# Rows of decay sums and betas brought to all partitions by a DRAM scratch tensor instead of one-hot products

## The chip, the cores and the metric

The kernel runs on one core of one Trainium2 chip. The metric is the device time of one execution in microseconds (us). Engines are named as in the profile: PE (TensorE, with PEld for its weight loads), DVE (VectorE), ACT (ScalarE), POOL (GpSimd) and SP (SyncE, which here only issues DMAs). PEq, ACTq, SPq and so on are the queues of the engines: register, wait and DMA-issuing instructions.

## The reference

One inference step of a one-layer decoder trunk over 256 prompt tokens and 8 sample tokens (264 columns in all, `T`): a gated delta rule with 8 heads beside a Conformer convolution branch, both merged by gates, then a mixture of 32 experts (top 4) with 403 MB of weights, then a per-layer input. The change lies in the gated delta rule:

```python
beta = jax.nn.sigmoid(beta_raw)                                  # (B, L, H)
g = -jnp.exp(a_log) * jax.nn.softplus(a_raw + dt_bias)
gc = jnp.cumsum(gcn, axis=-1)                                    # within a chunk
decay = jnp.exp(jnp.where(tril, gc[..., :, None] - gc[..., None, :], -jnp.inf))
kb = kc * bc[..., None]
a_mat = jnp.where(strict, jnp.einsum("bhncd,bhnsd->bhncs", kb, kc) * decay, 0.0)
...
w = jnp.einsum("bhncs,bhnsd->bhncd", t_inv, kb * jnp.exp(gc)[..., None])
qg = qc * jnp.exp(gc)[..., None]
```

Queries and keys lie in SBUF with the 128 channels of a head on the partitions and the tokens along the columns. beta and the sums of the decay (`gc`) belong to a token and a head, so as rows they lie on 8 partitions, one for each head, and every product with a key or a query wants a row on all 128 partitions.

## The kernel before

**Stages.** First come the input projections: 56 blocks of 128 columns, eight k-steps each (L1012), whose weights SP loads in 28 chunks of 1 MB into a ring of three slots (L660). Between the blocks, by a hand-written timetable, run the gated delta rule for four pairs of heads, the convolution of the Conformer branch and small early steps. Then follow the two branch outputs and the output projection (L1059, L1093), the router, and 16 groups of two experts each (L1205 up, L1252 down), whose 1 MB weight chunks SP loads (L616) as slots come free; the first 21 chunks may be loaded before the first group. At the end stands the per-layer gate (L1327).

**The timetable.** Each block is cut into three slots; every engine walks the same list and takes its own part of each entry. `GDN_STARTS` sets the slots at which the pairs g = 0 to 3 begin (28, 61, 94, 127), and `GDN_PLAN` lists the steps of a pair by slot. Pair g begins 33 slots after pair g - 1, so the last steps of a pair (`o`, `osq`, `onorm`, `oexp`, `ofin`) overlap the first of the next. In one slot the earlier pair's step comes first. An engine never goes ahead in its own list.

**The steps that matter, in order.** `nsq`: ACT squares queries and keys (L1477), after the state load of the pair (L1470, L1381). `norm`: PE sums the squares (L855), ACT takes logarithms from the banks (L1459). `nexp`: ACT's exponentials of the norms (L1496). `bcast`: PE multiplies the 8 rows of `gcF` and `betaT` (both in `rows8`) by a one-hot weight `sel8[:, h, :]` (L863), so that a bank holds one row on all 128 partitions: `bcg0`, `bcg1` for the decay sums and `bcb0`, `bcb1` for the betas of the pair's two heads. `decay`: DVE subtracts from the bank and clips (L1870, four 128x128 pieces into `dec`); ACT takes the exponential of the bank into `eg` (L1509, once for each head, behind that head's differences) and of `dec` (L1510). `nrm`: DVE scales queries and keys (L1858, L1859), multiplies keys by the beta bank into `kb` (L1862) and keeps the sample tokens' betas (L1863); POOL makes `kbg` and `qg` with `eg` (L2340, L2341). Later `mask`, `scores` (PE L834 by way of `products4`, DVE L1879 to L1883), `tokens` (PE L840, ACT L1516) and the triangular inverse.

**Banks.** Projection block n fills bank n % 2 and first waits until block n - 2 was emptied by ACT (L1594 to L1600 for q, k, v; L1582 and L1588 for the convolution's two halves; L1609 for gates) or by DVE after ACT (L2007 for z). The steps of the gated delta rule take banks 2 to 5 in turn. `wait_drained` and `to_drain` are these waits.

**Semaphores and tiles reused.** `eg` lies in `pair_space` and is one buffer for all pairs; `qg` belongs to one of two work spaces (`work[g % 2]`). `more_loaded` are 12 semaphores of which the last three are used only in the passes behind `pe.If(most > CAP)` (L1301).

Of the kernel before, what the change touches and what calls it, by code (L numbers as in the profile page):

```python
# [25 lines left out]
P = 128  # L26
# [96 lines left out]
def proj_of(what, i):  # L123
# [3 lines left out]

GDN_STARTS = [28, 61, 94, 127]

GDN_PLAN = [["nsq"], [], ["norm"], ["nexp", "bcast"], ["decay"], ["nrm"], [], ["mask"], ["scores"], ["tokens"], ["t1"],  # L130
# [3 lines left out]

GDN_JOBS = {"norm": ["n0", "n1", "n2", "n3"], "bcast": ["bcg0", "bcb0", "bcg1", "bcb1"],
            "scores": ["AT", "QK"], "tokens": ["kt", "vt"], "t1": ["T1"], "onorm": ["on0", "on1"]}
GDN_JOBS.update({x: [] for x in ("nsq", "nexp", "nrm", "decay", "mask", "store0", "store1", "osq", "oexp", "ofin",
                                "sc0", "sc1", "sc2", "sc3")})
SAMPLE_STEPS = {"kpre": ("kpre", 0), "kap": ("kap", 0), "skq": ("skq", 0), "ob": ("ob", 0), "kv0": ("kv", 0), "kv1": ("kv", 1)}
# [81 lines left out]
def build(nc, a, out):  # L221
    with ExitStack() as ctx:
# [64 lines left out]
        gbuf, ubuf, gsig = (carve(big, (NTB + i) * D, D) for i in range(3))  # L287
        b_stage = carve(big, (NTB + 1) * D, 2 * D)[0:2 * NE, :]

        xT = sbuf("xT", [P, KD, T])  # L290
        outputs = sbuf("outputs", [P, (H + 5) * T])
        oT = carve(outputs, 0, H, T)
# [39 lines left out]
        ident = sbuf("ident", [P, P])  # L332
        ones = sbuf("ones", [P, P])
        late = sbuf("late", [P, CHUNK_COLS])
        sel8 = carve(late, 0, H, P)[0:H]
        eye4 = sbuf("eye4", [P, NE])
        eye2 = eye4[0:2 * NE, :]
        eye_order = sbuf("eye_order", [2 * NE, NE])
# [398 lines left out]
        def _(pe):  # L737
# [105 lines left out]
            def gdn_step(g, step):  # L843
                def name(x):
                    return f"{x}.{g}"
# [5 lines left out]
                elif step == "norm":  # L851
                    pe.wait_ge(s["nsq"], g + 1)
                    for i in range(4):
                        b = to_fill(pe, name(f"n{i}"))
                        fill_done(name(f"n{i}"), mm(b[:, 0:T], ones[:], nsq[:, i, :], start=True, stop=True))  # L855
                elif step == "bcast":
                    pe.wait_ge(s["gcF_ready"], 1)
                    wait_drained(pe, "gcf")
                    wait_drained(pe, "ba")
                    for j in range(2):  # L860
                        for x, src in (("bcg", gcF), ("bcb", betaT)):
                            b = to_fill(pe, name(f"{x}{j}"))
                            fill_done(name(f"{x}{j}"), mm(b[:, 0:T], sel8[:, 2 * g + j, :], src, start=True, stop=True))  # L863
                elif step == "scores":
                    pe.wait_ge(s["nrm"], 2 * (g + 1))
                    pe.wait_ge(s["kb_ready"], 2 * (g + 1))
# [433 lines left out]
            group(first, loaded, None, GROUPS - 1, EVEN, False, True, True)  # L1300
            with pe.If(most > CAP):  # L1301
                last_scatter(first, GROUPS)
                extra_fills = [landings[x] for x in EXTRA_NAMES] + [0] * (RING - len(EXTRA_NAMES))
                with pe.Fori(1, PASSES) as j:
                    pe.wait_ge(more["pass_go"], j)
                    base = (j - 1) * GROUPS
                    gather(more, base)
                    group(more, more_loaded, extra_fills, base, EVEN, True, False)
                    with pe.Fori(1, GROUPS - 1) as n:
                        group(more, more_loaded, extra_fills, base + n, EVEN, False, False)  # L1310
                    end = base + (GROUPS - 1)
                    group(more, more_loaded, extra_fills, end, EVEN, False, True)
                    last_scatter(more, base + GROUPS)
# [57 lines left out]
        def _(act):  # L1371
# [33 lines left out]
            def early_step(name):  # L1405

                if name == "par0":
                    out_of(nc.scalar.copy(par[:], to_drain(act, "par0")[:, 0:45]), "par0")
                elif name == "par1":
                    b = to_drain(act, "par1")  # L1410
                    for t in range(4):
                        i = nc.scalar.copy(wconv[:, t, :].rearrange("p (g k j) -> p k g j", g=4, k=3),
                                           b[:, 24 * t:24 * (t + 1)].rearrange("p (k g j) -> p k g j", k=3, g=4))
                    out_of(i, "par1")
                elif name == "par2":
                    out_of(nc.scalar.copy(wdw[:].rearrange("p t b -> p (t b)"), to_drain(act, "par2")[:, 0:CK * CB]), "par2")
                elif name[0] == "x" and name[2] == "0":
                    t = int(name[1])
                    w = P if t < 2 else TS
                    b = to_drain(act, name)  # L1420
                    out_of(nc.scalar.copy(xT[:, 0:4, t * P:t * P + w], b[:, 0:4 * w].rearrange("p (k t) -> p k t", k=4)), name)
                elif name == "pT":
                    b = to_drain(act, name)
                    out_of(nc.scalar.copy(pT[:, :, 0:TP], b[:].rearrange("p (k t) -> p k t", k=2)), name)
                elif name == "pTs":
                    b = to_drain(act, name)
                    out_of(nc.scalar.copy(pT[:, :, TP:T], b[:, 0:2 * TS].rearrange("p (k t) -> p k t", k=2)), name)
                elif name == "ba":
                    b = to_drain(act, name)
                    tell(A(betaT, b[0:H, 0:T], ACT.Sigmoid))  # L1430
                    out_of(nc.scalar.copy(tmp8, b[32:32 + H, 0:T]), name)
                elif name == "sp":
                    act.wait_ge(s["params_loaded"], 16 * PARAM_DMAS)
                    tell(A(small8[:, 2:3], small8[:, 0:1], ACT.Exp))
                    act.wait_ge(s["sp_in"], 1)
                    tell(A(tmp8b, tmp8b, ACT.Exp), "e1_ready")
                elif name == "ln":
                    act.wait_ge(s["gates_in"], 1)
                    tell(A(tmp8b, tmp8b, ACT.Ln), "ln_ready")
                elif name == "gbt":  # L1440
                    out_of(nc.scalar.copy(gbt[:].rearrange("p i h -> p (i h)"), to_drain(act, "gbt")[:, 0:4 * H]), "gbt")
                elif name == "esc":
                    act.wait_ge(s["esc_in"], 1)
                    tell(A(esc[:], esc[:], ACT.Exp))
# [12 lines left out]
            def log(dst, name, scale):  # L1457
                b = to_drain(act, name)
                out_of(A(dst, b[:, 0:T], ACT.Ln, bias=eps[:, 0:1], scale=scale), name)  # L1459

            def gdn_step(g, step):
                def name(x):
                    return f"{x}.{g}"
# [7 lines left out]
                if step == "nsq":  # L1471
                    act.wait_ge(s["qkv_ready"], 6 * (g + 1))
                    act.wait_ge(s["sample_ready"], g + 1)
                    if g >= 2:
                        wait_drained(act, f"s2.{g - 2}")
                        wait_drained(act, f"o.{g - 2}")
                    tell(A(nsq[:], qkvT[:, 6 * g:6 * g + 4, :], ACT.Square), "nsq")  # L1477
                elif step == "skq":
                    b = to_drain(act, f"skq.{g}")
# [20 lines left out]
                elif step == "oexp":  # L1500
                    tell(A(ostd[:], ostd[:], ACT.Exp, scale=-0.5), "inverse_ostd")
                elif step == "decay":
                    if g:
                        act.wait_ge(s["sscaled"], 2 * g)
                        act.wait_ge(s["kbg_ready"], 2 * g)
                    for j in range(2):
                        b = to_drain(act, name(f"bcg{j}"))
                        act.wait_ge(s["dec_diff"], 4 * g + 2 * j + 2)
                        out_of(A(eg[:, j, :], b[:, 0:T], ACT.Exp), name(f"bcg{j}"))  # L1509
                    tell(A(dec[:], dec[:], ACT.Exp), "dec_exp")  # L1510
                elif step == "tokens":
                    for job, dst, col in (("kt", kd, esc[:, 0:2, :]), ("vt", vb, gbt[:, 2:4, :])):
# [246 lines left out]
        def _(dve):  # L1759
# [85 lines left out]
            def gdn_step(g, step):  # L1845
# [8 lines left out]
                elif step == "nrm":  # L1854
# [2 lines left out]
                    dve.wait_ge(s["inverse_norms"], g + 1)  # L1857
                    tell(v.scalar_tensor_tensor(q2, q2, float(P) ** -0.5, nstd[:, 0:2, :], ALU.mult, ALU.mult), "nrm")  # L1858
                    tell(v.tensor_tensor(k2, k2, nstd[:, 2:4, :], ALU.mult), "nrm")  # L1859
                    for j in range(2):  # L1860
                        b = to_drain(dve, name(f"bcb{j}"))
                        tell(v.tensor_tensor(kb[:, j, :], k_of(g, j), b[:, 0:T], ALU.mult), "kb_ready")  # L1862
                        out_of(v.tensor_copy(beta_s[:, j, :], b[:, TP:T]), name(f"bcb{j}"))  # L1863
                elif step == "decay":
                    for j in range(2):
                        h = 2 * g + j
                        b = to_drain(dve, name(f"bcg{j}"))
                        for c in range(2):

                            tell(v.tensor_scalar(dec[:, 2 * j + c, :], chunk(b, c), gct[:, c, h:h + 1], 0.0,  # L1870
                                                 ALU.subtract, ALU.min), "dec_diff")
                elif step == "mask":
                    dve.wait_ge(s["dec_exp"], g + 1)
# [416 lines left out]
        def _(pool):  # L2290
# [12 lines left out]
            tell(g_.memset(ones[:], 1.0), "consts")  # L2303
            tell(g_.memset(wba[:, :, H:32], 0.0))
            tell(g_.affine_select(out=causal[:], in_=ones[:], compare_op=ALU.is_ge, fill=0.0, base=0,
                                  pattern=[[1, P]], channel_multiplier=-1))
            tell(g_.tensor_copy(sel8[:], ident[0:H, 0:H].unsqueeze(2).broadcast_to([H, H, P])), "consts")
            for i in range(4):
                r = slice(NE * i, NE * (i + 1))
                tell(g_.tensor_copy(eye4[r, :], ident[r, r]))  # L2310
# [22 lines left out]
            def gdn_step(g, step):  # L2333
                AT, Dm, DT, M, QKT, kd, vb, dec, kb, kbg, qg, S1, nsq, nstd = work[g % 2]
                vn, osq = M, kb
                if step == "nrm":
                    pool.wait_ge(s["kb_ready"], 2 * (g + 1))
                    for j in range(2):
                        wait_drained(pool, f"bcg{j}.{g}")
                    tell(g_.tensor_tensor(kbg[:], kb[:], eg[:], ALU.mult), "kbg_ready")  # L2340
                    tell(g_.tensor_tensor(qg[:], qkvT[:, 6 * g:6 * g + 2, :], eg[:], ALU.mult), "kbg_ready")  # L2341

# [41 lines left out]
```

## Time and profile before

| what | value |
|---|---|
| device time, median of 3 runs | 1440.19 us (1439.32 to 1441.13) |
| the profiled execution | 1440.25 us, of it 1438.5 us span |
| PE busy | 1350.0 us (94%), PEld 777.8 (54%) |
| DVE busy, ACT busy, POOL busy | 463.6 us (32%), 295.1 us (21%), 24.2 us (2%) |
| mean granted TensorE clock | 0.996 |
| DMA moved | 463.13 MB, 322 GB/s over the span |

The page cuts the span into 40 slices of 36 us. In the first twelve DMA moves 85 to 288 GB/s; from the fifteenth to the last but two it moves 412 to 422 GB/s. DVE and ACT are busiest in the first ten slices, which are the input projections with the gated delta rule; in the experts' stage they are busy a tenth or two. A share of busy time over the span thus says little on the first stage, and the rows below are taken from stretches of it.

How to read the rows: a timeline or chain row has the start and the length in us, then engine, line, operation, the tile written and those read, and how many instructions were merged; a bracket gives how long the engine stood idle before and who ended that. In the chain of waits, "issue" is time without a wait that the profile shows, and a queue's name (ACTq) stands for its own instructions.

### The profile page before, as it was taken

To read this page: it belongs to the slowest core of one execution; us is meant where nothing else is said; L and a number is where in the kernel's file an instruction comes from. 1 tells how busy PE (TensorE), PEld (TensorE's weight loads), DVE (VectorE), ACT (ScalarE), POOL (GpSimd) and SP (SyncE) were. 2 spreads that over 40 slices of the span, in tenths; PEclk is the share of its full clock that TensorE was granted. 3 is DMA by queue.
4 is the path that set the end of the run, shared out by engine and by line. 5 is a ranking of instruction groups with operands and counts; after the bars stand their busy time and mean duration, and the time that the engine had idled before them with its cause. 6 is when DMAs were issued, how large, how long until landed. Compare 5 with 4: busy or idle time off the path is not lost.

```text
span 1438.5 us, 19892 instructions
## 1 busy us (share of the span) xinstructions
PE 1350.0 (94%) x7689; PEld 777.8 (54%) x7689; DVE 463.6 (32%) x1023; ACT 295.1 (21%) x629; POOL 24.2 (2%) x56
## 2 busy tenths in 40 slices
PE   8999898999999999999989899898988979999997
PEld 7887777788886444444424434254342534534355
DVE  3666877764233411211202202022020211202134
ACT  4645453444212100000001000010000100101024
POOL 3000000000000000000000000000000000000000
PEclk9999999999999999999999999999999999999998
DMA  7424243563687999999999999999999999999951
GB/s 216 137 89 127 85 136 103 165 212 99 231 288 270 402 415 421 420 420 421 421 420 420 422 421 421 421 421 422 420 421 422 421 421 415 421 422 421 420 200 31
DMA packets 123126, 463.13 MB, mean 322 GB/s; under 512 B 11142, under 2 KB 70047, under 8 KB 75311
## 3 DMA queue, kind: packets, MB, share of 16 engines
q1 hardware_dynamic: 106837, 452.99, 78.9%
q10 hardware_dynamic: 16193, 8.84, 2.1%
q8 instruction: 64, 1.05, 0.3%
q14 instruction: 32, 0.25, 0.1%
HBM read 455.78 MB, written 6.68 MB: 321 GB/s over the span
## 4 chain that ended last, share of the span: by engine, by line
PE 64%; DMA 16%; SPq 11%; DVE 3%; ACT 3%; issue 2%; ACTq 0%; POOL 0%; DVEq 0%; POOLq 0%
PE bank L1205 14%; DMA ring<-in_w_gate_up 13%; PE bank L1252 12%; PE bank L1012 11%; SPq L616 10%; PE bank L1144 5%; PE bank L1273 4%; PE bank L1059 3%; PE bank L834 2%; PE bank L1093 2%; PE bank L1327 2%; DMA late<-in_w_gate_up 2%; DMA dedicated<-in_w_gate_up 2%; PE bank L1191 1%; PE bank L1230 1%
## 5 line engine op out<-in xcount | busy, mean ns | idle before, releaser
L1205 PE MATMUL bank<-ring,lent 128*64 128x512 f32 (+1 forms) x1832 | 379.0, 595 | 43.5 <-DMA ring<-in_w_gate_up 43.4
L1205 PEld LDWEIGHTS bank<-ring,lent 128*64 128x64 f32 (+1 forms) x1832 | 122.0, 131 | 275.0 <-issue 274.5
L1012 PE MATMUL bank<-lent,ring 128*128 128x264 f32 x896 | 224.8, 391 | 5.1 <-ACT lent L1600 1.6
L1252 PE MATMUL bank<-ring,lent 128*64 128x512 f32 (+1 forms) x928 | 184.3, 595 | 0.0
L1012 PEld LDWEIGHTS bank<-lent,ring 128*128 128x128 f32 x896 | 160.8, 190 | 38.4 <-issue 10.2
L2159 DVE TENSOR_SCALAR big<-bank 128x512 f32<-128x512 f32 x32 | 20.6, 686 | 408.9 <-PE bank L1205 408.9
L1688 ACT ACTIVATE big<-big 128x512 f32<-128x512 f32 x32 | 19.5, 629 | 468.4 <-DVE big L2159 468.4
L1252 PEld LDWEIGHTS bank<-ring,lent 128*64 128x64 f32 (+1 forms) x928 | 56.4, 129 | 106.8 <-issue 101.3
L1144 PEld LDWEIGHTS bank<-st,big 88*128 88x128 f32 x768 | 87.0, 192 | 13.6 <-issue 12.2
L1144 PE MATMUL bank<-st,big 88*128 88x128 f32 x768 | 90.3, 277 | 0.6 <-ACT pair_space L1685 0.5
L2177 DVE TENSOR_TENSOR xT<-xT,bank 128x264 f32<-128x264 f32 x128 | 55.0, 430 | 98.5 <-PE bank L1273 97.1
L1676 ACT COPY outputs<-bank 128x512 f32<-128x512 f32 x32 | 17.2, 588 | 276.0 <-PE bank L1252 276.0
L1273 PE MATMUL bank<-rstd,outputs 128*128 128x264 f32 x256 | 65.4, 400 | 2.4 <-issue 2.4
L2114 DVE CAST selector<-eye_order 64x64 fp32r (+3 forms) x30 | 4.6, 186 | 187.0 <-PE bank L1205 187.0
L1987 DVE SCALAR_TENSOR_TENSOR lent<-lent,spare 128x256 f32<-128x256 f32 x120 | 58.2, 485 | 4.3
L1273 PEld LDWEIGHTS bank<-rstd,outputs 128*128 128x128 f32 x256 | 47.4, 195 | 22.3 <-issue 15.4
L834 PE MATMUL bank<-ring 128*128 128x128 f32 x320 | 42.4, 277 | 5.6 <-DVE ring L1887 3.9
L834 PEld LDWEIGHTS bank<-ring 128*128 128x128 f32 x320 | 40.6, 191 | 10.6 <-DVE ring L1887 5.0
L1205 PE MATMUL bank<-dedicated,lent 128*64 128x512 f32 (+1 forms) x120 | 35.9, 594 | 1.8 <-DMA pair_space<-in_w_gate_up 1.3
L1205 PE MATMUL bank<-late,lent 128*64 128x512 f32 (+1 forms) x80 | 29.0, 595 | 2.7 <-DMA dedicated<-in_w_gate_up 2.7
L1093 PE MATMUL bank<-lent,ring 128*128 128x264 f32 x128 | 29.7, 387 | 1.1 <-DVE lent L2057 1.1
L1670 ACT COPY lent<-bank 128x512 f32<-128x512 f32 x32 | 18.7, 586 | 53.9 <-PE bank L1144 53.9
(428 smaller groups left out, 1403.9 us busy)
## 6 DMA issues: line engine op xcount, KB each, us to landing
ring<-in_w_gate_up SPq DMA_DIRECT2D x205, 1024.0 KB, 22.0
ring<-in_w_down SPq DMA_DIRECT2D x100, 1024.0 KB, 23.9
ring<-in_w_in SPq DMA_DIRECT2D x28, 1024.0 KB, 5.3
dedicated<-in_w_gate_up SPq DMA_DIRECT2D x13, 1024.0 KB, 24.0
dedicated<-in_w_down SPq DMA_DIRECT2D x9, 1024.0 KB, 24.1
late<-in_w_gate_up SPq DMA_DIRECT2D x8, 1024.0 KB, 23.5
outputs<-in_w_gate_up SPq DMA_DIRECT2D x7, 1024.0 KB, 26.3
lent<-in_w_gate_up SPq DMA_DIRECT2D x7, 1024.0 KB, 23.6
```

What stands on the lines that cost most here:

```text
L616: sp.dma_start(dst, src).then_inc(sem, 16)
L834: last = mm(b[:, i * P:(i + 1) * P], lhs(i), rhs(i), start=True, stop=True)
L1012: last = mm(b[:, 0:T], w[:, k, o:o + P], aT[:, k, :], start=k == 0, stop=k == KD - 1)
L1059: last = mm(b[:, 0:T], w[:, k, o:o + P], rhs(k), start=k == 0, stop=k == n_k - 1)
L1093: last = mm(b[:, 0:T], w[:, k, o:o + P], aT[:, k, :], start=k == 0, stop=k == KD - 1)
L1144: last = mm(aux[h][:, i * SLOTS:(i + 1) * SLOTS], hm_tok[0:TB, j, k * P:(k + 1) * P], onehot[:, j, :], start=j == 0, stop=j == NTB - 1)
L1205: last = mm(bank[t][lo:hi, :], x_slots[:, c, lo:hi], w, start=False, stop=c == KD - 1)
L1252: last = mm(bank[4 + t][lo:hi, :], hT[:, m, lo:hi], w, start=m == 0, stop=m == KD - 1)
L1273: mm(bank[SCATTER_BANKS[i]][:, 0:T], y[:, i * P:(i + 1) * P], spread, start=True, stop=True).then_inc(sm["sc_filled"], 1)
L1327: last = mm(b[:, 0:T], w[:, k, P * (i % 2):P * (i % 2) + P], aT[:, k, :], start=k == 0, stop=k == KD - 1)
L1987: tell(v.scalar_tensor_tensor(x, up[:, i, tap:tap + TP], w, x, ALU.mult, ALU.add))
L2177: v.tensor_tensor(xT[:, i, :], xT[:, i, :], bank[SCATTER_BANKS[i]][:, 0:T], ALU.add).then_inc(sm["sc_added"], 1)
```

## The change

Of each pair's steps `bcast` goes, with its four products, the one-hot tensor `sel8` and its making on POOL. Once, in the early step `pTs` (slot 19), ACT writes `rows8` (8 partitions x 2 x 264) to a DRAM tensor `head_rows`. In each pair's `nsq`, behind its waits and ahead of the squares, ACT issues two DMAs that read the pair's two rows from `head_rows` with a broadcast over 128 partitions: the decay sums into `eg`, the betas into `qg`. DVE waits for the DMAs (`decays_spread`, `betas_spread`) where it waited for the banks and reads SBUF; ACT takes the exponential of `eg` in place, once for both heads, behind all four differences. The sample tokens' betas are copied once for both heads, ahead of the two products. POOL waits for `dec_exp` instead of the two banks. The three semaphores are the last of `more_loaded`, and the passes behind `most > CAP` start their count from what these got (`[16, 64, 64]`).

```diff
-GDN_PLAN = [["nsq"], [], ["norm"], ["nexp", "bcast"], ["decay"], ["nrm"], ...
+GDN_PLAN = [["nsq"], [], ["norm"], ["nexp"], ["decay"], ["nrm"], ...
...
+        head_rows = nc.dram_tensor("head_rows", (H, 2, T), FP32).ap()
+        rows_stored, decays_spread, betas_spread = more_loaded[len(EXTRA_NAMES):]
...
-                elif step == "bcast":
-                    pe.wait_ge(s["gcF_ready"], 1)
-                    wait_drained(pe, "gcf")
-                    wait_drained(pe, "ba")
-                    for j in range(2):
-                        for x, src in (("bcg", gcF), ("bcb", betaT)):
-                            b = to_fill(pe, name(f"{x}{j}"))
-                            fill_done(name(f"{x}{j}"), mm(b[:, 0:T], sel8[:, 2 * g + j, :], src, start=True, stop=True))
...
                     out_of(nc.scalar.copy(pT[:, :, TP:T], b[:, 0:2 * TS].rearrange("p (k t) -> p k t", k=2)), name)
+                    act.wait_ge(s["gcF_ready"], 1)
+                    wait_drained(act, "gcf")
+                    act.dma_start(head_rows, rows8[:]).then_inc(rows_stored, 16)
...
+            def spread_rows(g, betas):
+
+                act.wait_ge(rows_stored, 16)
+                if g:
+                    act.wait_ge(s["sscaled"], 2 * g)
+                    act.wait_ge(s["kbg_ready"], 2 * g)
+                for dst, x, done in ((eg, 1, decays_spread), (betas, 0, betas_spread)):
+                    src = head_rows[2 * g:2 * g + 2, x, :].unsqueeze(0).broadcast_to([P, 2, T])
+                    act.dma_start(dst, src).then_inc(done, 16)
...
                         wait_drained(act, f"o.{g - 2}")
+                    spread_rows(g, qg)
                     tell(A(nsq[:], qkvT[:, 6 * g:6 * g + 4, :], ACT.Square), "nsq")
...
                 elif step == "decay":
-                    if g:
-                        act.wait_ge(s["sscaled"], 2 * g)
-                        act.wait_ge(s["kbg_ready"], 2 * g)
-                    for j in range(2):
-                        b = to_drain(act, name(f"bcg{j}"))
-                        act.wait_ge(s["dec_diff"], 4 * g + 2 * j + 2)
-                        out_of(A(eg[:, j, :], b[:, 0:T], ACT.Exp), name(f"bcg{j}"))
+                    act.wait_ge(s["dec_diff"], 4 * g + 4)
+                    tell(A(eg[:], eg[:], ACT.Exp))
                     tell(A(dec[:], dec[:], ACT.Exp), "dec_exp")
...
+                    dve.wait_ge(betas_spread, 16 * (g + 1))
+                    tell(v.tensor_copy(beta_s[:], qg[:, :, TP:T]))
                     for j in range(2):
-                        b = to_drain(dve, name(f"bcb{j}"))
-                        tell(v.tensor_tensor(kb[:, j, :], k_of(g, j), b[:, 0:T], ALU.mult), "kb_ready")
-                        out_of(v.tensor_copy(beta_s[:, j, :], b[:, TP:T]), name(f"bcb{j}"))
+                        tell(v.tensor_tensor(kb[:, j, :], k_of(g, j), qg[:, j, :], ALU.mult), "kb_ready")
                 elif step == "decay":
+                    dve.wait_ge(decays_spread, 16 * (g + 1))
                     for j in range(2):
                         h = 2 * g + j
-                        b = to_drain(dve, name(f"bcg{j}"))
                         for c in range(2):
 
-                            tell(v.tensor_scalar(dec[:, 2 * j + c, :], chunk(b, c), gct[:, c, h:h + 1], 0.0,
+                            tell(v.tensor_scalar(dec[:, 2 * j + c, :], chunk(eg[:, j, :], c), gct[:, c, h:h + 1], 0.0,
                                                  ALU.subtract, ALU.min), "dec_diff")
...
                     pool.wait_ge(s["kb_ready"], 2 * (g + 1))
-                    for j in range(2):
-                        wait_drained(pool, f"bcg{j}.{g}")
+                    pool.wait_ge(s["dec_exp"], g + 1)
```

## Rows read from the trace of the kernel before

**Rows 1.** The page's chain that ended last, share of the span by engine.

```profile
PE 64%; DMA 16%; SPq 11%; DVE 3%; ACT 3%; issue 2%; ACTq 0%; POOL 0%; DVEq 0%; POOLq 0%
```

**Rows 2.** Stretches: length, busy us of PE, PEld, DVE, ACT, POOL, clock, DMA share, GB/s.

```profile
455.00:460.00 5.00, 5.00 (x29) 2.48 (x30) 0.00 (x0) 0.00 (x0) 0.00 (x0) 1.00 0.43 155
...
470.00:480.00 10.00, 10.00 (x48) 3.32 (x46) 8.52 (x36) 0.00 (x0) 0.00 (x0) 1.00 1.01 428
```

**Rows 3.** Chain of waits in pair 1, 128 to 172 us: start, us, what.

```profile
128.30 0.59 ACT outputs L1549
...
128.91 0.39 ACTq L1381
...
129.40 1.09 ACT ring L1477
...
139.02 0.78 DVE outputs L1910
...
141.45 0.40 ACT pair_space L1509
...
145.26 1.60 PE bank L1012 x6
```

**Rows 4.** Timeline of PE in pair 1, around the removed step.

```profile
135.29 1.30 PEld L1012 LDWEIGHTS bank<-lent,ring 128*128 128x128 f32 x6
...
136.94 1.63 PEld L863 LDWEIGHTS bank<-rows,late 8*128 8x128 f32 x8 [0.34 <-issue]
...
138.91 3.41 PEld L1012 LDWEIGHTS bank<-lent,ring 128*128 128x128 f32 x16 [0.34 <-issue]
...
145.26 1.60 PE L1012 MATMUL bank<-lent,ring 128*128 128x264 f32 x6 [1.19 <-ACT lent L1600]
```

**Rows 5.** Timeline in pairs 0, 2 and 3, at the same steps.

```profile
64.33 1.28 ACT L1459 ACT_TABLE_LOAD   x1 [0.84 <-PE bank L855]
...
70.07 0.81 ACT L1509 ACTIVATE pair_space<-bank 128x264 f32<-128x264 f32 x2
...
73.74 1.60 PE L1012 MATMUL bank<-lent,ring 128*128 128x264 f32 x6 [0.20 <-ACT outputs L1582]
...
221.40 1.60 PE L1012 MATMUL bank<-lent,ring 128*128 128x264 f32 x6 [1.62 <-DVE big L2007]
...
284.56 1.28 ACT L1459 ACT_TABLE_LOAD   x1 [0.21 <-PE bank L961]
...
296.20 1.60 PE L1012 MATMUL bank<-lent,ring 128*128 128x264 f32 x6 [0.63 <-ACT big L1609]
```

**Rows 6.** The page's DMA issues: what, engine, count, KB each, us to landing.

```profile
st<-in_state_gdn ACTq DMA_DIRECT2D x6, 512.0 KB, 4.1
```

**Rows 7.** Timeline at single places: two issues on SP, ACT after `pTs`, last scatter.

```profile
17.36 2.92 SPq L567 DMA_DIRECT2D brt<-in_b_router  x1
...
52.12 0.42 ACT L1567 ACTIVATE outputs<-spare 128x256 f32<-128x256 f32 x1 [0.90 <-DVE spare L1950]
...
396.81 0.77 SPq L616 DMA_DIRECT2D pair_space<-in_w_down  x1
...
1389.58 5.49 PE L1273 MATMUL bank<-rstd,outputs 128*128 128x264 f32 x16 [2.36 <-issue]
```

**Rows 8.** Groups by line and form, whole span: busy us, mean ns of one.

```profile
L1870 DVE TENSOR_SCALAR ring<-bank,smalls 128x128 f32<-128x128 f32 x16 | 5.6, 351 | 2.5 <-PE bank L863 2.0
...
L1780 DVE TENSOR_SCALAR ring<-ring,smalls 128x1024 f32<-128x1024 f32 x1 | 0.8, 753 | 0.0
...
L2279 DVE TENSOR_SCALAR big<-xT,par 128x264 f32<-128x264 f32 x1 | 0.4, 357 | 0.0
...
L1501 ACT ACTIVATE pair_space<-pair_space 128x528 f32<-128x528 f32 x4 | 2.6, 642 | 0.0
```

**Rows 9.** Stretches with the granted clock: in pair 2, and behind 1390 us.

```profile
220.00:221.00 1.00, 0.00 (x0) 0.00 (x0) 0.09 (x1) 0.78 (x2) 0.00 (x0) 1.00 0.16 19
...
1390.00:1393.40 3.40, 3.40 (x10) 2.55 (x9) 1.62 (x4) 1.54 (x3) 0.00 (x0) 0.50 0.02 5
```

More of the change, by code:

```diff
@@ L128 @@
 GDN_STARTS = [28, 61, 94, 127]
-GDN_PLAN = [["nsq"], [], ["norm"], ["nexp", "bcast"], ["decay"], ["nrm"], [], ["mask"], ["scores"], ["tokens"], ["t1"],
+GDN_PLAN = [["nsq"], [], ["norm"], ["nexp"], ["decay"], ["nrm"], [], ["mask"], ["scores"], ["tokens"], ["t1"],
             ["ad0", "kpre"], ["dm0"], ["kap"], ["ad1", "tr0"], ["dm1"], ["skq"], ["ad2", "tr1", "sc0"], ["dm2", "sc1"], ["ob"],
@@ L133 @@
             ["vn0", "store1"], ["s1"], ["ks"], ["vn1"], ["s2", "o"], [], ["osq"], ["onorm"], ["oexp"], ["ofin"]]
-GDN_JOBS = {"norm": ["n0", "n1", "n2", "n3"], "bcast": ["bcg0", "bcb0", "bcg1", "bcb1"],
-            "scores": ["AT", "QK"], "tokens": ["kt", "vt"], "t1": ["T1"], "onorm": ["on0", "on1"]}
+GDN_JOBS = {"norm": ["n0", "n1", "n2", "n3"], "scores": ["AT", "QK"], "tokens": ["kt", "vt"], "t1": ["T1"], "onorm": ["on0", "on1"]}
 GDN_JOBS.update({x: [] for x in ("nsq", "nexp", "nrm", "decay", "mask", "store0", "store1", "osq", "oexp", "ofin",
@@ L334, in build @@
         late = sbuf("late", [P, CHUNK_COLS])
-        sel8 = carve(late, 0, H, P)[0:H]
         eye4 = sbuf("eye4", [P, NE])
@@ L1302, in _ @@
                 last_scatter(first, GROUPS)
-                extra_fills = [landings[x] for x in EXTRA_NAMES] + [0] * (RING - len(EXTRA_NAMES))
+                extra_fills = [landings[x] for x in EXTRA_NAMES] + [16, 64, 64]
                 with pe.Fori(1, PASSES) as j:
@@ L2305, in _ @@
             tell(g_.affine_select(out=causal[:], in_=ones[:], compare_op=ALU.is_ge, fill=0.0, base=0,
-                                  pattern=[[1, P]], channel_multiplier=-1))
-            tell(g_.tensor_copy(sel8[:], ident[0:H, 0:H].unsqueeze(2).broadcast_to([H, H, P])), "consts")
+                                  pattern=[[1, P]], channel_multiplier=-1), "consts")
             for i in range(4):
```

## The prediction

> **What bounds the kernel now.** I read the chain of waits of the whole span first, then the same chain in one pass of the gated-delta schedule, then the timeline of that pass, and last the stretches around the places where TensorE (PE) stands. The chain of the span gives PE 64%, DMA 16%, SP's queue 11% [rows 1]. From about 460 us the weights of the experts stream without a break: 428 GB/s in 470 to 480, but 155 GB/s in 455 to 460, where the loads still wait for PE [rows 2]. So the end is DMA's, but DMA's unbroken stretch begins when PE has come through the first stage. Whatever the first stage gains or loses before 455 us I carry one to one to the end.
>
> In the first stage PE issues nearly all the time, yet that is not the same as being on the path. The pass of pair 1 shows it: the last step of pair 0 releases ScalarE (ACT) at 128.30, ACT issues a state load (0.39), starts the squares at 129.40, and is then in one row of work down to the second half of the exponentials at 141.45; VectorE (DVE) comes in for the final product at 139.02. PE gets on at 145.26, when ACT has emptied its bank [rows 3]. PE does the four products that the change removes inside this stretch, and then stands for 1.19 us [rows 4]. At the same place it stands 0.20 us in pair 0, 1.62 in pair 2 and 0.63 in pair 3 [rows 5]. The reader is to see that the removed work lies ahead of a wait in all four passes.
>
> **PE's products, removed.** In pair 1 the weight loads before the step end at 135.29 + 1.30 = 136.59, and the next projection's begin at 138.91: 2.32 us of PE, with the 0.34 of issue on both sides [rows 4]. Four passes: 9.3 us. None of it is on the path: PE reaches the wait of [rows 4, 5] 2.32 us earlier and stands that much longer, because the bank it waits for is emptied by ACT, or by DVE after ACT. What is late next is the same as now, ACT's row of work. Ending sooner would need a shorter row on ACT, so I turn to that.
>
> **The two transfers' issue on ACT.** They are put after the wait for the queries and keys and before the squares, that is between 128.91 + 0.39 and 129.40 [rows 3]. One issue on ACT takes 0.39, and 0.10 lies between issue and squares for two satisfied waits, so 0.05 a wait [rows 3]. Two issues (0.78), two gaps of 0.04 and three waits (0.15) are 1.0 us. ACT hangs on PE's last step at 128.30, so in pairs 1 and 2 all of it is on the path: +2.0. In pair 3 ACT afterwards stands 0.21 us for PE [rows 5], which covers as much: +0.8. In pair 0 ACT stands 0.84 us for PE ahead of its table load at 64.33 [rows 5], and more before: 0. Sum +2.8. Bounds: the nearest rows for transfers issued close behind others are on SP, 0.77 for the third in a row and 2.92 for the only broadcast of the trace, which stood behind a load of 1 MB and one of 128 KB of short pieces [rows 7]. I take 0.39, the row on ACT itself; 0.77 would add 0.76 a pass (+2.3 in three), 2.92 would add 5.1 a pass (+15).
>
> The Trainium skill ("DMA: Bandwidth & Descriptors", section "Issuing engines are not separate DMA queues") says that the issuing sequencer's time is usually small relative to the DMA itself. Here the 0.39 are indeed small beside the 4.1 us of a landing, but the landing is hidden and the issue is not; by the rule alone the +2.8 would be left out and the forecast below would be 1443.1.
>
> **Differences and exponentials.** Before, DVE's four differences read the bank (0.351 us each) and ACT's first exponential overlaps them. After, they read the copied row in SBUF; the nearest rows, one scalar operand on 264 and on 1024 columns from SBUF, take 0.357 and 0.753 [rows 8], half a ns a column, which makes 0.29 at 128 columns, an estimate; bounds 0.2 and 0.35. ACT's exponential becomes one, in place, that has to wait for all four: 528 columns take 0.642 [rows 8] where 0.40 was left after the last difference [rows 3]: +0.24. Against it 4 x 0.06 = 0.24. Net 0 in pairs 1 to 3, with -0.4 to +0.24 a pass. In pair 0 DVE has its differences done before ACT is free at 70.07, where ACT spends 0.81 on two exponentials [rows 5]; one takes 0.642: -0.2.
>
> **The rest.** Of two small copies of beta on DVE one goes, after the products that others wait for; only pair 2 has DVE next on the path: -0.1 (bounds 0 and -0.2). The wait of GpSimd for the exponentials instead of the banks comes true earlier than the products it waits for anyway: 0. The write of the eight rows to DRAM costs ACT one issue of 0.4 at about 51 us; ACT then stands 0.90 us for DVE [rows 7]: 0, or +0.4 without that cover. The transfers themselves (270 KB each, eight of them) are 0 in time: the decay row is issued at about 129.5 and first read at 139.80 (end of the product at 139.02 + 0.78), 10 us later [rows 3]; a state load of 512 KB lands in 4.1 us [rows 6], and both rows together are as many bytes behind one such load. Without that cover each us of lateness is one us in each of the three later passes. Behind DVE's new wait stand the conv taps and the mask, and PE's scores wait for those.
>
> Sum so far: -0.2 + 2.8 - 0.1 = +2.5 us.
>
> **TensorE's clock.** The trace has one place where PE stands longer than it does in the passes now: 2.36 us before the last scatter at 1389.58. From 1390.0 to 1393.4 the granted clock is 0.50, the lower level, and 16 passes take 5.49 us [rows 7, 9]. Half of those 3.4 us is lost, 1.7. In pair 2, where PE stands 1.62 us, the clock stays at 1.00 [rows 5, 9]. After the change PE stands 0.20 + 2.32 - 0.2 = 2.3 us in pair 0, 3.5 in pair 1, 3.9 in pair 2 and 2.9 in pair 3 (0.63 + 2.32). Each is about as long as the one that let the clock fall, or longer. In pairs 0, 1 and 3 PE's own work follows on the path; in pair 2 DVE does, and a slow PE is covered there. So each of three places can cost up to 1.7 us; a fall that comes early in the wait costs less, as part of the slow stretch is spent standing. I take 1.6 each, and two falls of three as the likeliest: +3.2. One fall gives +1.6, three +4.8, none 0.
>
> **The forecast.** The sum is made against the profiled execution: span 1438.50 and 1.75 around it, 1440.25, which is 0.06 above the median 1440.19. 1440.25 + 2.5 + 3.2 = 1445.9 us; with one fall 1444.3.
>
> **Rivals.** (1) The clock holds. PE is dense on both sides of the waits, other than before 1389.58, where it ended a part. Then only the sum stays: 1442.8. (2) All three places fall, since each stand is about as long as the one before 1389.58 or longer: 1440.25 + 2.5 + 4.8 = 1447.6. The Trainium skill would have it so ("TensorE: Matmul & The Clock Gate", section "HAM oscillation — how this bites in real kernels"): it tells of a kernel whose array fell back to half rate at every wait for data. (3) Not slower: PE's time comes through. PE has 64% of the chain [rows 1], and pair 0 had nearly no wait (0.20) before. It decides itself at the end of ACT's row: if PE's bank there were free when PE arrives, all 9.3 us would go, 1440.25 - 9.3 + 2.8 = 1433.8. Against it: in all four passes that bank's reader is the last to come [rows 4, 5]. (4) The rows land late: 128 partitions read the same 1056 bytes of DRAM, and no row shows how fast. At 13 us instead of under 10 it costs 3 in each of three passes: 1440.25 + 2.5 + 9 = 1451.8, falls of the clock not counted. (5) The issue is dear: at 0.77 to 2.92 each, 1445.1 to 1458 before any fall.
>
> **How the numbers follow.** Forecast (one or two falls) 0.44, none 0.20, three 0.17, PE's time comes through 0.07, late rows 0.05, dear issue 0.07. A measurement of this kernel tells 0.2% (2.9 us, so 1437.3 to 1443.1) from no change. Same: 0.15 of the case without a fall and 0.06 of the forecast with one cheap fall, 0.21. Faster: 0.07. Slower: 0.72. The range runs from 1441.8 (no fall, differences at their lower bound) to 1450; outside lie rival 3, rival 4, half of rival 5 and a little of rival 1, about 0.19.
>
> **What would show it.** Right: in the profile after, two issues of about 0.4 us on ACT ahead of each pass's squares; PE standing 2 to 4 us before the projection at the places of [rows 4, 5], for ACT or DVE; a granted clock of 0.50 behind some of those waits; differences of DVE below 0.351; no wait of DVE for a DMA. The distance from pair 0's release to the start of the streaming grows by 4 to 6 us, and the streaming itself keeps its rate. Wrong: PE's waits there stay as they are and 455 us comes earlier (rival 3), DVE stands for DMA (rival 4), or the issues on ACT are longer than 0.5 (rival 5).

## The result and the profile after

The changed kernel takes 1446.31 us (median of 5 runs, 1445.35 to 1448.58) against 1439.90 for the kernel before, measured beside it: a ratio of 1.0047 with a 95% interval of 1.0032 to 1.0062. The forecast was 1445.9, slower. The profiled execution of the changed kernel is one of 1446.31 us with a span of 1444.6; its mean granted clock is 0.993, where the kernel before had 0.996.

The chain by engine of the page after, to be laid beside [rows 1]:

```profile
PE 65%; DMA 16%; SPq 9%; ACT 3%; DVE 3%; issue 3%; ACTq 1%; POOL 0%; DVEq 0%; POOLq 0%
```

Nothing in it tells where 6 us went, except that ACT's queue now has a share. The chain of waits in pair 1 does (start, us, what), beside [rows 3]:

```profile
127.62 0.59 ACT outputs L1550
...
128.23 0.39 ACTq L1373
...
128.81 0.44 ACTq L1464
...
129.28 0.49 ACTq L1464
...
129.82 1.09 ACT ring L1483
...
139.44 0.78 DVE outputs L1911
...
141.53 0.65 ACT pair_space L1510
...
145.59 2.25 PE bank L1004 x6
```

The two new issues (L1464) take 0.44 and 0.49 us, and the squares start 2.20 us after the release at 127.62, where it was 1.10 before. From the squares' start to the end of the exponential it is 12.36 us (141.53 + 0.65 - 129.82), where it was 12.45. So pair 1 costs 1.01 us more up to PE, and nearly all of it is issue.

PE's waits in 55 to 325 us by what ended them (us in total, times, longest us), beside [rows 5]; from the first row on they belong to pairs 2, 1, 3 and 0:

```profile
PE bank L1004 <- DVE big L2008: 3.7, 1, 3.7
...
PE bank L1004 <- ACT lent L1601: 3.3, 1, 3.3
...
PE bank L1004 <- ACT big L1610: 2.7, 1, 2.7
...
PE bank L1004 <- ACT outputs L1583: 2.2, 1, 2.2
```

Each stand has grown by 2.0 to 2.1 us: the products' time is now spent standing. What comes behind the stands is in the stretches of one microsecond (the columns of [rows 2]), for pairs 1, 2 and 3:

```profile
147.00:148.00 1.00, 1.00 (x4) 0.79 (x4) 0.93 (x3) 0.00 (x0) 0.04 (x1) 0.50 0.27 62
226.00:227.00 1.00, 0.79 (x2) 0.05 (x2) 0.91 (x3) 0.00 (x0) 0.00 (x0) 0.50 0.07 25
301.00:302.00 1.00, 1.00 (x4) 0.80 (x3) 0.62 (x1) 0.00 (x0) 0.92 (x2) 0.50 0.00 0
```

The granted clock is 0.50, the lower level (1.2 GHz), for 3.4 us behind three of the four stands. In pair 0 it stays at 1.00:

```profile
74.00:77.00 3.00, 3.00 (x24) 2.81 (x23) 2.93 (x3) 0.00 (x0) 1.13 (x1) 1.00 0.50 172
```

In the kernel before it is 1.00 all the way from 50 to 460 us.

A table of landmarks puts the parts in order. "Release" is the start of ACT's copy of a pair's output (128.30 in [rows 3]), "PE on" the start of PE's block behind the stand [rows 4, 5], and the last landmark is the first product of the experts (454.88 before, 460.27 after). All lengths are in us, read off the timelines of one profiled execution each. The kernels below the second column are the experiments that follow; E7 has no visible stand in pair 3, so its last two stretches are one.

| stretch | before | after | E1 | E2 | E3 | E4 | E6 | E7 | E8 | E9 |
|---|---|---|---|---|---|---|---|---|---|---|
| pair 1, release to PE on | 16.96 | 17.97 | 17.96 | 16.86 | 16.89 | 18.05 | 16.24 | 15.55 | 15.56 | 16.68 |
| to the release of pair 2 | 58.71 | 60.37 | 58.71 | 58.65 | 58.68 | 60.28 | 58.66 | 60.27 | 60.33 | 58.66 |
| pair 2, release to PE on | 17.43 | 18.36 | 18.37 | 17.33 | 17.36 | 18.45 | 16.70 | 15.54 | 15.55 | 16.68 |
| to the release of pair 3 | 59.17 | 58.95 | 58.94 | 59.99 | 58.89 | 59.17 | 58.90 | 58.89 | 58.89 | 59.12 |
| pair 3, release to PE on | 15.63 | 16.38 | 16.38 | 15.59 | 15.62 | 16.47 | 14.99 | | 14.56 | 15.69 |
| to the first expert product | 158.68 | 160.62 | 158.94 | 160.34 | 158.70 | 158.92 | 158.67 | 173.51 | 158.96 | 158.68 |
| rest of the span | 983.6 | 984.3 | 981.3 | 981.6 | 983.5 | 981.9 | 981.9 | 983.2 | 982.8 | 982.2 |

From before to after: -0.68 up to the first release, + 1.01 + 1.66 + 0.93 - 0.22 + 0.75 + 1.94, which makes 5.39 at the first expert product, and 0.7 in the rest, 6.1 in all. The odd rows are ACT's issues, the even ones, in pairs 1 and 3, the clock.

Most of the -0.68 is there before anything that the change touches on PE. These are PE's first products, before and then after:

```profile
2.84 5.20 PE L743 MATMUL bank<-ones 128*128 128x128 f32 x24 [2.84 <-POOL ones L2303]
```

```profile
2.83 4.66 PE L743 MATMUL bank<-ones 128*128 128x128 f32 x24 [2.83 <-POOL ones L2304]
```

PE's projection block near 44 us, ahead of all four pairs, starts at 44.04 before and 43.54 after, and at 43.55 in E9, which has no part of the change. Counted from that block the first release comes 84.26 us later before and 84.08 after, so 0.18 of the 0.68 belongs to pair 0.

### The profile page after: what moved, and what is told of

It is laid out like the page before. It is cut to its first block, busy times and chain, and to the rows that moved or that the text cites. A ratio compares the mean times of both kernels' runs of the same rounds, so it can differ in the third digit from the quotient of the medians.

```text
span 1444.6 us, 19802 instructions
## 1 busy us (share of the span) xinstructions
PE 1346.7 (93%) x7657; PEld 775.6 (54%) x7657; DVE 461.1 (32%) x1019; ACT 294.2 (20%) x625; POOL 23.8 (2%) x55
## 3 DMA queue, kind: packets, MB, share of 16 engines
q8 instruction: 63, 1.03, 0.3%
## 4 chain that ended last, share of the span: by engine, by line
PE 65%; DMA 16%; SPq 9%; ACT 3%; DVE 3%; issue 3%; ACTq 1%; POOL 0%; DVEq 0%; POOLq 0%
PE bank L1197 14%; PE bank L1244 14%; DMA ring<-in_w_gate_up 13%; PE bank L1004 10%; SPq L616 8%; PE bank L1136 5%; PE bank L1265 4%; PE bank L1051 3%; PE bank L834 2%; PE bank L1085 2%; PE bank L1319 2%; DMA dedicated<-in_w_gate_up 2%; DMA late<-in_w_gate_up 2%; PE bank L1183 1%; PE bank L1222 1%
```

## The experiments

The theory: ACT's issues lie on the path at their own length (2.7 us in three pairs), the removed products did not lie on it, and the stands that they leave let the clock fall (some 3.4 us). Rivals: the time is in the transfers themselves or in DVE's new reads; or the stands cost nothing and the issues cost more.

**E1, the products' place kept busy.** The changed kernel with four unread products of 256 columns in the old place, so it does more work.

```diff
-GDN_PLAN = [["nsq"], [], ["norm"], ["nexp"],
+GDN_PLAN = [["nsq"], [], ["norm"], ["nexp", "fill"],
...
+                elif step == "fill":
+                    b = to_fill(pe, name("AT"))
+                    for _ in range(4):
+                        mm(b[:, 0:256], ones[:], causal[:].unsqueeze(1).broadcast_to([P, 2, P]), start=True, stop=True)
```

> The changed kernel, and at the place of the removed step PE works through four products of ones with the causal mask, 256 columns each, into the bank that its scores fill next; nobody reads them. Theory (ACT's issues lengthen the path by 2.7, and the longer stands of PE let the clock fall, which cost 1.66 behind pair 1 and about 1.6 behind pair 3): PE stands 1.5, 2.0 and 1.0 us in pairs 1 to 3 instead of 3.3, 3.7 and 2.7, the clock stays at 1.00 between 50 and 400 us, and the time is about 3.2 us less, 1443.1. Rival A (the issues and what follows on ACT make the whole loss, the clock's falls lie beside the path): 1446.3. Rival B (PE's removed work had come off the path and other costs outweighed it): 7 us more, 1453.

Measured: 1443.74 us (10 runs), ratio to before 1.0027 (1.0018 to 1.0037), 2.6 us below the changed kernel; the profiled execution is the shortest of the ten, 1442.19. PE's waits at the same places:

```profile
PE bank L1008 <- DVE big L2012: 2.0, 1, 2.0
...
PE bank L1008 <- ACT lent L1605: 1.5, 1, 1.5
...
PE bank L1008 <- ACT big L1614: 1.0, 1, 1.0
...
PE bank L1008 <- ACT outputs L1587: 0.5, 1, 0.5
```

Two stretches of it, in pairs 1 and 2:

```profile
147.00:148.00 1.00, 1.00 (x7) 0.84 (x6) 1.00 (x1) 0.07 (x1) 0.97 (x1) 1.00 0.14 32
226.00:227.00 1.00, 1.00 (x5) 0.74 (x4) 0.93 (x3) 0.00 (x0) 0.68 (x1) 0.50 0.01 2
```

Work added to PE makes the kernel faster. The table tells why: the odd rows stay as they were (17.96 for 17.97), so products at this place are not on the path; of the even rows, those of pairs 1 and 3 give back 1.66 and 1.68. In pair 2 the clock still falls, against what I had written, and costs nothing (58.94 for 58.95).

**E2, the issues out of the path.** The changed kernel, with the transfers of pairs 1 to 3 issued before ACT waits for the output of the pair before, where ACT stands anyway.

```diff
-                    spread_rows(g, qg)
+                    if g == 0:
+                        spread_rows(0, qg)
...
                 elif step == "o":
+                    if g < 3:
+                        if g >= 1:
+                            wait_drained(act, f"s2.{g - 1}")
+                            wait_drained(act, f"o.{g - 1}")
+                        spread_rows(g + 1, work[(g + 1) % 2][10])
                     b = to_drain(act, name(step))
```

> The changed kernel, with the two transfers of pairs 1 to 3 issued ahead of ACT's wait for the bank of step o of the pair before, where ACT stands about 2 us, instead of behind that wait. Theory: the issues come off ACT's row, 0.95 in pairs 1 and 2 and 0.75 in pair 3, so -2.7; PE's stands shrink by as much, to 2.3, 2.7 and 2.0, which is about where the clock fell or held before, so between none and both of the 1.6 each come off too: 1440.4 to 1443.6. Rival (the issues cost nothing, the clock is the whole loss): 1446.3 with the falls as they are.

Measured: 1444.66 us (5 runs, 1441.66 to 1446.20), ratio 1.0035 (1.0022 to 1.0049). In the table all three odd rows are back at before's lengths: 1.11, 1.03 and 0.79 us less than after, 2.93 together. Against what I had written, PE's stands are as long as after, 3.7, 3.3 and 2.7 in pairs 2, 1 and 3: the waits ahead of them shrink too (in pair 1 from 0.54 and 1.19 us to one of 0.84), so PE arrives earlier by as much. So the clock still falls, in this execution in pairs 2 and 3:

```profile
226.00:227.00 1.00, 1.00 (x7) 1.00 (x7) 1.00 (x1) 0.00 (x0) 0.92 (x2) 0.50 0.06 16
299.50:301.00 1.50, 1.50 (x7) 1.29 (x6) 0.46 (x1) 0.00 (x0) 1.50 (x1) 0.50 0.00 0
```

In pair 1 it did not fall behind the same stand of 3.27 us. In pair 2 the fall is longer (223 to 230 us) and for once not covered, 59.99 for 58.9. The issue term holds in the trace at its full size; in the time only 1.65 us of it come out, and 1444.66 lies above the range that I had written. The profiled execution took 1441.66 us at a mean clock of 0.994, the other four 1444.10 to 1446.20 at 0.989 to 0.991. They lost more to the clock than the trace shows; at which places isn't on record.

**E3, both.** E2 with the unread products of E1.

> Both edits: the transfers issued ahead of ACT's wait, and PE kept at work at the place of the removed step. Theory: both costs are gone and nothing is gained, 1440.0 with 0.7 to either side, the same as the kernel before (1439.9). If a third cost is in the change (DMA traffic of the rows, DVE's new waits, the order of the copies), it is what remains above 1440.

Measured: 1440.64 us (11 runs), ratio 1.0005 (0.9996 to 1.0014): the time of the kernel before. All rows of the table are within 0.3 us of before's; the first release, ahead of them, comes 1.30 us later (E4 tells of it). So two things, ACT's issue time and PE's stands, make up the whole loss, and transfers, differences, exponentials and copies together are worth nothing to speak of. Taken singly, they gave 2.6 and 1.65 back, together 5.7: with the issues gone from the path, a stand can still cost as much as before.

**E4, the transfers alone.** The kernel before, with its products, and the transfers added and waited for, but not read.

```diff
+                    act.dma_start(head_rows, rows8[:]).then_inc(rows_stored, 16)
...
+                    spread_rows(g, qg)
                     tell(A(nsq[:], qkvT[:, 6 * g:6 * g + 4, :], ACT.Square), "nsq")
...
+                    act.wait_ge(decays_spread, 16 * (g + 1))
...
+                    pool.wait_ge(betas_spread, 16 * (g + 1))
```

> The kernel before, with the transfers added and unread: the rows are written to DRAM and both transfers issued in each pair where the change has them; ACT and GpSimd wait for their landing before they write the same tiles, and all else is as before, PE's products too. Theory: ACT's row is longer by 0.95, 0.95 and 0.75, +2.7, 1442.6; PE stands 2.2, 2.6 and 1.4 us, so one fall of the clock can come on top in pair 1: 1444.2 at most. Rival (the issues cost nothing): 1439.9.

Measured: 1445.59 us (6 runs, 1442.96 to 1447.28), ratio 1.0035 (1.0023 to 1.0047). This is above what I expected. Its three odd rows are 1.09, 1.02 and 0.84 above before's, as the issues should be, 2.95 in all; the two lowest times (1442.96 and 1443.07) fit this sum alone, though no trace of them was kept. PE's stands are not the 2.2, 2.6 and 1.4 that I had written but 1.18, 1.61 and 0.62, as before. What the profiled execution loses beyond the sum lies in two places, and 1.8 us of it come back in the rest of the span. One is pair 0, where the issues were to cost nothing; this is line L1474, the issues of the transfers (ns min/median/max), and below it the first pair on ACT's timeline:

```profile
L1474 ACTq DMA_DIRECT2D pair_space<-head_rows x4: 372/384/442, 60.4 to 287.8; - x4
L1474 ACTq DMA_DIRECT2D ring<-head_rows x4: 491/492/2413, 60.9 to 288.2; - x4
```

```profile
60.88 2.41 ACTq L1474 DMA_DIRECT2D ring<-head_rows  x1
63.34 1.08 ACT L1493 ACTIVATE ring<-ring 128x1056 f32<-128x1056 f32 x1 [2.92 <-issue]
```

One issue takes 2.41 us there, and its squares wait for it. The other place is the clock:

```profile
70.00:73.00 3.00, 3.00 (x8) 2.31 (x9) 1.55 (x3) 2.89 (x5) 0.00 (x0) 0.53 0.00 1
169.50:172.00 2.50, 2.50 (x10) 2.35 (x11) 1.69 (x4) 0.00 (x0) 0.00 (x0) 0.50 0.00 0
```

Up to the first release this execution is 2.24 us behind before's, 1.80 of it behind the block near 44 us, and the fall that begins at 169.1 costs 1.57 (60.28 for 58.71). E2 and E3 have such an issue too, 2.50 and 2.44 us, at the same place, and no fall in pair 0; counted from the block near 44 us their first release comes 85.18 and 85.19 us later, where the five other changed kernels have 84.02 to 84.08. So the long issue is worth 1.1 us when it comes, and it came in three of the eight profiled executions with these transfers. Why it came there was not tried.

**E6, the differences earlier.** In the changed kernel ACT stands 1.08 us for DVE's differences in pair 1, since DVE takes them behind the pair before's last product. Rows in SBUF are there long before, so E3 with the differences one slot earlier:

```diff
-                elif step == "decay":
+                elif step == "nexp":
                     dve.wait_ge(decays_spread, 16 * (g + 1))
```

> Changed kernel with the row transfers of pairs 1 to 3 issued ahead of ACT's wait for the output step, four unread products at the old place of the removed ones, and in addition DVE's differences one slot earlier, ahead of the pair before's last output product (rows that arrive by transfer stand ready there, products in PSUM would not). ACT stands 1.08 us for the differences in pair 1 of the changed kernel, of which 0.42 us covers the issue of the state load. Theory (the stand is on the path): 0.66 us less in each of pairs 1 to 3, 1440.6 - 2.0 = 1438.6 us, and ACT's stand ahead of the exponential gone. Rival (the differences only push DVE's or POOL's own later work back by the same 1.1 us, and DVE then ends last): 1440.6 us.

Measured: 1438.41 us (11 runs), ratio 0.9990 (0.9981 to 0.9999), 2.2 us below E3, where 2.0 was expected; the profiled execution took 1435.9 and has no fall of the clock ahead of 1426 us. ACT's exponential of the decay sums in pair 1, after and in E6:

```profile
141.53 0.64 ACT L1510 ACTIVATE pair_space<-pair_space 128x528 f32<-128x528 f32 x1 [1.08 <-DVE ring L1871]
```

```profile
139.95 0.64 ACT L1515 ACTIVATE pair_space<-pair_space 128x528 f32<-128x528 f32 x1 [0.46 <-ACT ring L1507]
```

DVE no longer ends the wait (what is left is the state load's issue in between), and the three odd rows are 0.65, 0.66 and 0.63 shorter than E3's. This is the one gain here that rests on the rows' coming by transfer; whether the products could be moved earlier as well was not tried.

**E7, the state loads moved as well.** E6 with ACT's other issues taken off the row: the first state load goes ahead of the wait for the output, the second and the store of the final state behind the decays.

```diff
-                if g and step in ("nsq", "decay"):
-                    j = 0 if step == "nsq" else 1
-                    act.wait_ge(s[f"state_stored{j}"], 16 * g)
-                    load(st[:, j, :, :], state_in[2 * g + j], f"state_loaded{j}")
+                if g and step == "mask":
+                    act.wait_ge(s["state_stored1"], 16 * g)
+                    load(st[:, 1, :, :], state_in[2 * g + 1], "state_loaded1")
+                    store_final(g - 1)
...
                         spread_rows(g + 1, work[(g + 1) % 2][10])
+                        act.wait_ge(s["state_stored0"], 16 * (g + 1))
+                        load(st[:, 0, :, :], state_in[2 * g + 2], "state_loaded0")
```

> The kernel of the run before, and ACT's three other issues of a pair taken from between the output copy and the decays: the state load of the first head goes ahead of the wait for the output step, that of the second head and the store of the pair before's final state go behind the decays (step mask). Each issue is 0.39 to 0.49 us on ACT in the traces. Theory (each issue of ACT in this stretch is on the path, at its own length): a further 1.2 to 1.3 us for each of pairs 1 to 3, 1434.8 to 1435.5 us, faster than both kernels. Rival (with ACT's issues gone another engine ends last, DVE's norms products or PE's): a third of it, about 1437.5 us.

Measured: 1436.24 us (11 runs), ratio 0.9977 (0.9968 to 0.9986). It is the fastest here, 2.2 us below E6 and less than expected. Of 1.2 to 1.3 us a pair the odd rows give 0.69 and 1.16, and the last two stretches of pair 3 together 0.15. One reason is in the group of ACT's table loads ahead of the norms' logarithms (busy us, mean ns, idle before), first after, then E7:

```profile
L1454 ACT ACT_TABLE_LOAD x3 | 3.8, 1283 | 0.1
```

```profile
L1458 ACT ACT_TABLE_LOAD x3 | 3.8, 1283 | 2.2 <-PE bank L957 2.2
```

ACT now arrives too early and stands 2.2 us in three pairs for PE (0.3 in E6). The other is the clock. At 164.7 us PE stands 2.52 us for DVE in E6 and E7 alike; in E6 the eight products behind it take 1.16 us, in E7 1.57:

```profile
164.71 1.16 PE L834 MATMUL bank<-ring 128*128 128x128 f32 x8 [2.52 <-DVE ring L1898]
```

```profile
164.70 1.57 PE L834 MATMUL bank<-ring 128*128 128x128 f32 x8 [2.52 <-DVE ring L1904]
...
166.06 1.97 PE L1008 MATMUL bank<-lent,ring 128*128 128x264 f32 x4
```

The granted clock is 0.50 from 165.3 to 168.7 in E7 and 1.00 there in E6, and the stretch to pair 2 is 60.27 for 58.66.

**E8, E7 without the unread products.**

> The kernel of the run before without the four unread products, so that PE stands as long in each pair as in the changed kernel, less what the moved issues took. Theory (a long stand of PE lets its clock fall, 1.6 us each where PE ends last): 1.6 to 3.2 us slower than the run before, and stretches at granted clock 0.50 in two or three of pairs 1 to 3. Rival (the stands are now short enough, since ACT reaches PE earlier): the same as the run before within 0.5 us, no such stretch.

Measured: 1437.57 us (11 runs), ratio 0.9986 (0.9977 to 0.9995), 1.3 us above E7, just under the 1.6 to 3.2 of the theory; the two intervals overlap. PE stands 2.2, 2.2, 2.7 and 1.7 us in pairs 0 to 3; the clock falls in pairs 1 and 2 and not in pair 3. One fall is on the path (60.33 for 58.66, where E7 lost as much at 165), the other is covered (58.89).

**E9, the kernel before with the loads moved.** No part of the change, only the two state loads and the store moved as in E7.

> The kernel before, no part of the change, with the two state loads and the store of the final state moved on ACT as above. It tells how much of the gain of the combined version the transfers make possible, and how much the moved issues alone give. Theory (issues of ACT on the path at their own length, where its wait for the differences does not cover them): about 0.8 us for each of pairs 1 to 3, 1440.1 - 2.5 = 1437.6 us, 2 to 3 us behind the combined version. Rival (the differences, which here wait for the products, end last and take all of it back): 1440.1 us.

Measured: 1437.22 us (11 runs), ratio 0.9984 (0.9975 to 0.9993), close to the 1437.6 of the theory, though its trace shows only 1.0 us of it in the odd rows. Of the other 2.1 of its span, 0.5 lies ahead of the block near 44 us, where no edit is, and 1.4 in the rest of the span, where this execution has no fall at the last scatter. So the time is 2.9 us shorter, and that the moved issues gave more than 1.0 of it isn't shown. E7 lies 1.0 below it and the intervals overlap: that transfers, once everything around them is moved, beat the products at all isn't shown.

## Why the prediction was right

**What bounds the kernel.** The stage up to 455 us was to carry over to the end one to one. It did after: +5.4 at the first expert product, +6.1 at the end. As a rule it is rougher than I put it. The rest of the span varies from 981.3 to 984.3 over ten profiled executions without regard to the kernel. Most of this goes with the clock at the last scatter [rows 7, 9]: the five that fall there (before, after, E3, E7, E8) have 982.8 to 984.3, the other five 981.3 to 982.2.

**Products.** Predicted 9.3 us off PE and none off the path; stands of 2.3, 3.5, 3.9 and 2.9. Measured 2.2, 3.3, 3.7 and 2.7, and E1 shows the odd rows unchanged with work back in that place. Rival 3, PE's time coming through, is out.

**Issues.** Predicted 1.0, 1.0 and 0.8; the odd rows grew by 1.01, 0.93 and 0.75, and in E2's trace 2.9 came back by moving the issues and nothing else. The Trainium skill ("DMA: Bandwidth & Descriptors", section "Issuing engines are not separate DMA queues") calls the issuing sequencer's time usually small beside the DMA. The trace agrees as to size, 0.4 to 0.5 beside a median of 4.6 to landing, and E2 shows that here it is the smaller one that counts. Pair 0 was to cost nothing. That held after, but not in E2, E3 and E4, where the second issue took 2.4 to 2.5. This is rival 5, at one place and in some executions, and the step that missed it is the cover of pair 0: it was sized for an issue of 0.39.

**Differences and exponentials.** 0.29 us each was the estimate from neighbouring shapes; this is the line of the differences after (ns min/median/max), where it was 351 [rows 8]:

```profile
L1871 DVE TENSOR_SCALAR ring<-pair_space,smalls x16: 285/286/290, 65.3 to 296.3; 128x128 f32<-128x128 f32 x16
```

Net in pair 1 it is -0.09 us, for a forecast of 0, and in pair 0 -0.18, for a forecast of -0.2.

**Transfers.** 0, and rival 4 is out: they land long before they are read, and no wait of DVE ends with one; this is the issuing line's own view:

```profile
DMA to landing us min/median/max: 4.2/4.6/6.3
```

DMA's share of the chain is what it was.

**Clock.** Two falls of 1.6 on the path out of pairs 0, 1 and 3, a third one in pair 2 covered: measured falls in pairs 1, 2 and 3, the even rows +1.66, -0.22 and +1.94. The size was taken from the one place where the kernel before falls [rows 7, 9]. One reading of the prediction was wrong: it has the 2.36 us at the last scatter as the one stand that is longer than those in the passes. In the pass of pair 1 of the kernel before, PE stands 2.52 us for DVE, and the clock stays at 1.00 behind it:

```profile
165.97 1.16 PE L834 MATMUL bank<-ring 128*128 128x128 f32 x8 [2.52 <-DVE ring L1887]
```

```profile
165.00:170.00 5.00, 4.03 (x77) 3.41 (x78) 4.68 (x10) 0.00 (x0) 0.00 (x0) 1.00 0.15 25
```

So the trace before already had one long stand with a fall behind it and one without. The Trainium skill ("TensorE: Matmul & The Clock Gate", section "HAM oscillation — how this bites in real kernels") tells of a kernel that fell at every wait for data, with waits of about 3 to 5 us; two of the three stands of rival 2 (2.3 and 2.9 us) are shorter, so it does not have three falls as rival 2 says. The runs here agree with it only in part: a stand of 3.27 us let the clock fall after and not in E2, one of 2.52 did in E7 and not in E6, one of 1.97 did in E1, and 2.20 after and 2.78 in E2, both in pair 0, did not. Which stand lets it fall is thus not settled by its length alone, and a chance was the right form for it.

So both terms of the sum stand: 2.5 forecast and 2.5 measured for what ACT and DVE do (1.01 + 0.93 + 0.75 - 0.18), 3.2 and 3.4 for the clock. That what nothing here ties to the change, -0.5 at the start and +0.7 in the rest of the span, cancels in this execution is luck, and so in part is the number of falls: the five executions of the changed kernel have mean clocks of 0.989 to 0.993. By the prediction's own bounds the range would begin at 1441.6 (1442.8 less three times 0.4) and not 1441.8; nothing hangs on it.

## What to carry to other kernels

Work taken from an engine that then only stands longer is not free to remove: look at what the stand does to TensorE's clock (1.6 us a fall here), and whether that engine's own work comes next on the path. Price a transfer by its issue on the engine that issues it, and put the issue where that engine stands anyway; a hidden landing says nothing about that. Before replacing work, see whether the row that bounds can be shortened as it is: the kernel before with three issues moved (E9) was 2.9 us faster, of which the trace shows 1.0 at their place, where the change lost 6.4.

## What the runs showed of the hardware that was not expected

- The second of two issues in a row on ACT, 0.49 us at the median, took 2.50, 2.44 and 2.41 us in pair 0 of E2, E3 and E4, and about 0.5 at the same place in the changed kernel, E1, E6, E7 and E8.
- The granted clock fell in E4 at 70.2 us, where PE had stood no more than 0.22 us at a time since 50 us, but had just worked through the products whose weights fill 8 rows of 128. The kernel before has the same products and no fall there. What else decides it stays open.
- At the same stand the clock falls in one execution and not in another: PE's 2.52 us for DVE in pair 1 come in all ten profiled executions, and a fall begins at their end in two (E4, E7). So a single profile shows which falls are possible and not how often they come.
